# Own-row projections of a hybrid encoder step: 80 rows in three row blocks and four column groups of TensorE

**Profiler page.** One profiled execution on the slowest core, in us unless ns is written; L12 is line 12 of the kernel. 1 busy time (PEld: TensorE's weight loads), 2 busy tenths in 40 slices (PEclk: granted clock), 3 DMA queues, 4 the chain that ended last, 5 costly groups with the idle time before them and its releaser, 6 DMA issues.

```text
span 488.7 us, 6292 instructions; the slowest of 8 cores (483.4 to 488.7 us)
## 1 busy us (share of the span) xinstructions
PE 442.9 (91%) x2131; PEld 305.5 (63%) x2131; DVE 265.5 (54%) x577; ACT 243.0 (50%) x431; POOL 247.5 (51%) x227
## 2 busy tenths in 40 slices
PE   3999999999998799798978999999999999998983
PEld 3687867868755578587867888334545555544541
DVE  1686798582458235575588321311243654756884
ACT  4636788953742743643343525042256445344652
POOL 1365777733424245375665814100157777837732
PEclk9999999999999999799998999999999999998997
DMA  7986331210234224412133212699998979788800
GB/s 208 318 237 230 116 127 46 86 43 2 88 110 149 86 87 104 154 45 87 48 111 145 86 44 71 229 306 316 347 294 302 318 222 349 262 302 267 308 0 25
DMA packets 23767, 81.54 MB, mean 167 GB/s; under 512 B 3118, under 2 KB 4006, under 8 KB 23608
## 3 DMA queue, kind: packets, MB, share of 16 engines
q1 hardware_dynamic: 22722, 78.38, 49.1%
q0 software_dynamic: 800, 2.74, 1.5%
q10 hardware_dynamic: 214, 0.03, 0.0%
HBM read 78.34 MB, written 2.80 MB: 166 GB/s over the span
## 4 chain that ended last, share of the span: by engine, by line
PE 64%; DVE 17%; ACT 8%; issue 6%; DMA 4%; ACTq 0%; DVEq 0%
PE pg L769 46%; PE pm L769 14%; DMA t_last_raw<-in_weights_dram 3%; ACT t_tmp L1651 2%; DVE t_uv L1262 2%; DVE t_WL L1171 2%; ACT L1651 2%; DVE t_more_WL L1171 2%; ACT t_WH L1651 1%; PE pm L992 1%; DMA t_kvT<-in_x_dram 1%; DVE t_uv L1255 1%; DVE t_ug L1255 1%; DVE t_tmp L1502 1%; DMA t_raw<-in_weights_dram 1%
## 5 line engine op out<-in xcount | busy, mean ns | idle before, releaser
L2041 POOL TENSOR_TENSOR t_WL<-t_raw,t_WH 128x512 fp32r<-128x512 f32 (+1 forms) x56 | 98.9, 1778 | 113.2 <-ACT t_WH L1651 112.9
L769 PEld LDWEIGHTS pm<-t_tmp 128*128 128x128 f32 x344 | 48.6, 193 | 16.9 <-issue 7.3
L769 PE MATMUL pm<-t_tmp 128*128 128x128 f32 x344 | 53.2, 280 | 4.8 <-ACT t_tmp L1651 4.8
L1651 ACT ACTIVATE t_tmp<-pm 128x512 f32<-128x512 f32 (+1 forms) x52 | 27.5, 531 | 49.3 <-PE pm L992 29.3
L1651 ACT ACTIVATE t_WH<-t_raw 128x512 fp32r<-128x512 f32 (+2 forms) x59 | 46.3, 806 | 10.8 <-PE pg L769 7.9
L769 PE MATMUL pg<-t_XH,t_WH 128*128 128x512 f32 (+1 forms) x120 | 50.4, 420 | 0.9 <-DVE t_XL L1164 0.8
L769 PE MATMUL pg<-t_XL,t_WH 128*128 128x512 f32 (+1 forms) x120 | 46.9, 391 | 0.0
L2147 POOL TENSOR_TENSOR t_tmp<-t_tmp,t_lev 128x256 f32<-128x256 f32 x40 | 30.4, 769 | 27.5 <-PE pm L992 12.6
L769 PE MATMUL pg<-t_XH,t_WL 128*128 128x512 f32 x112 | 43.8, 391 | 0.0
L1651 ACT ACT_TABLE_LOAD x27 | 34.6, 1283 | 1.7 <-PEq L2299 1.3
L1512 DVE SCALAR_TENSOR_TENSOR t_tmp<-pm,t_tmp 128x256 f32<-128x256 f32 x32 | 13.6, 424 | 39.0 <-PE pm L769 38.1
(11 more groups left out here) (355 smaller groups left out, 1019.0 us busy)
## 6 DMA issues: line engine op xcount, KB each, us to landing
t_raw<-in_weights_dram SPq DMA_DIRECT2D x76, 512.0 KB, 5.2
t_more_raw<-in_weights_dram SPq DMA_DIRECT2D x30, 512.0 KB, 6.2
t_last_raw<-in_weights_dram SPq DMA_DIRECT2D x28, 512.0 KB, 6.9
t_kvT<-in_x_dram SPq DMA_DIRECT2D x4, 512.0 KB, 7.6
t_tmp<-in_mem_prompt_dram SPq DMA_DIRECT2D x1, 1024.0 KB, 12.5
t_memT<-in_mem_cols_dram SPq DMA_DIRECT2D x1, 1024.0 KB, 15.7
t_Kn<-in_cache_mem_k_dram SPq DMA_DIRECT2D x1, 1024.0 KB, 7.4
t_Vn<-in_cache_mem_v_dram SPq DMA_DIRECT2D x1, 1024.0 KB, 9.8
```

Source lines behind the costliest of these rows:

```text
L769: return pe.matmul(out, lhsT, rhs, start=start, stop=stop)
L1651: return act.activation(out, in_, fn, **kw)
L2041: q = pool.tensor_tensor(low_of(n)[:, m], buffer(n)[:, m], high_of(n)[:, m].bitcast(F32), ALU.subtract)
```

**Starting point.**

| | before |
|---|---|
| median time of 2 runs | 490.68 us (490.27 to 491.1) |
| time of the profiled execution | 490.42 us |
| span of its slowest core | 488.7 us (the eight cores: 483.4 to 488.7) |
| TensorE matmuls busy | 442.9 us, 91% of the span, 2131 instructions |
| TensorE weight loads busy | 305.5 us, 63% |
| VectorE / ScalarE / GpSimd busy | 265.5 / 243.0 / 247.5 us |
| chain that ended last | PE 64%, DVE 17%, ACT 8%, issue 6%, DMA 4% |

**Computes.**

```python
proj = rmsnorm(x) @ w_in                 # [L, 1024] @ [1024, 3592], float32
a_qkv, a_z, a_b, a_a, b_x, b_gate, c_q, c_f, c_i, c_g = split(proj)
qkv, a_conv_new = causal_dwconv(a_qkv, a_conv_prev, a_conv_w)   # width 4
q, k, v = split(silu(qkv))               # q: 4 heads of 128
o_a, a_s_new = gated_delta_rule(l2norm(q), l2norm(k), v, g, beta, a_s)
o_a = rmsnorm(o_a) * silu(a_z)
y_b = rg_lru(b_x) * gelu(b_gate)
o_c = hgrn2(silu(c_q), ...) * silu(c_g)
x += concat[o_a, y_b, o_c] @ w_out       # then memory attention and a ConvFFN
```

**Patch.** For the three groups q, `bg_cq` and z a part becomes twelve products. The 80 rows are cut in blocks of 32, 32 and 16, and the 512 columns in four quarters; a block of rows is stationary in each of four column groups of the array, and each group gets its own quarter of the columns. The result lies in PSUM as 128 partitions (quarter x row of the block) by 3 x 128. ScalarE copies 128x384 in place of 80x512. The turn is two 128x128 transposes and a product that picks the 16 rows of each quarter. VectorE takes the result in two copies each time; q's is put together in `pre_m` ahead of the taps. The state's rows for q are now added by VectorE after the first tap, so that their load and the selection matrix go; the store of q's last three rows is four DMAs, one for each quarter.

```diff
+COL_TILED = ("q", "bg_cq", "z")
+TOP, REST = 64, N - 64
...
-                    sp.dma_start(rows_q[N:N + PRE, :], state_a_conv[0, 0][:, 0:WIDE]).then_inc(own_loaded, 16)
...
+                elif kind in COL_TILED:
+                    w = by_k(buffer(n), kind)[:, k, :]
+                    for r in range(3):
+                        own = XO[:, kk, 32 * r:min(32 * r + 32, N)]
+                        for j in range(4):
+                            o = bank(BANK[g])[32 * j:32 * j + own.shape[1], P * r:P * r + P]
+                            q = mm(o, own, w[:, P * j:P * j + P], begins and r == 0, ends, within=r > 0)
...
+                if kind in COL_TILED:
+                    rows = rows_q if kind == "q" else rows_m
+                    for t in range(2):
+                        pe.transpose(to[:, t * P:t * P + P], rows[:, t * P:t * P + P], ident[:])
+                    mm(to[:, 256:256 + 4 * REST], rows[:, 256:384], heads(ident[:])[:, :, 0:REST]).then_inc(*turn_pe.did(g, "t"))
+                    return
                 for j in range(COLS[kind] // P):
                     c = slice(j * P, (j + 1) * P)
-                    if kind == "q":
-                        q = mm(to[:, j * P:j * P + N], rows_q[0:N + PRE, c], turn_q[0:N + PRE, :])
...
                 elif kind == "bg_cq":
                     v.wait_ge(const_ready, CONSTS)
-                    v.tensor_copy(cqT[:, :, FROM:P], pre[:, 2:4, 0:N])
-                    v.tensor_copy(gateT[:], pre[:, 0:2, 0:N]).then_inc(*post_dve.did(g, "evac"))
+                    for x, to in enumerate((gateT, cqT[:, :, FROM:P])):
+                        lo, hi = turned_parts(g, slice(2 * x, 2 * x + 2))
+                        v.tensor_copy(to[:, :, 0:TOP].rearrange("p h (r i) -> p h r i", r=2), lo)
+                        q = v.tensor_copy(to[:, :, TOP:N], hi)
+                    q.then_inc(*post_dve.did(g, "evac"))
...
+            def turned_parts(g, blocks):
+
+                lo = turn_bank(g)[:, 0:256].rearrange("p (r j i) -> p j r i", r=2, j=4)[:, blocks]
+                hi = turn_bank(g)[:, 256:256 + 4 * REST].rearrange("p (j i) -> p j i", j=4)[:, blocks]
+                return lo, hi
...
-                pre = heads(turn_bank(g))
+                pre = pre_m[:, 0, 0:HEADS * N].rearrange("p (h i) -> p h i", i=N)
+                if j == 0:
+                    lo, hi = turned_parts(g, slice(0, 4))
+                    v.tensor_copy(pre[:, :, 0:TOP].rearrange("p h (r i) -> p h r i", r=2), lo)
+                    v.tensor_copy(pre[:, :, TOP:N], hi).then_inc(*tap_dve.did(0, "pre"))
+                    settle(tap_dve)
                 for b in range(4):
...
+                if j == 0:
+                    settle(tap_dve)
+                    settle(past_dve)
+                    o = qT4[:, :, INJ - O0:INJ - O0 + PRE]
+                    v.tensor_tensor(o, o, past[:, 0, :, 0:HEADS].rearrange("p t h -> p h t"), ALU.add).then_inc(*tap_dve.did(0, "state"))
...
+                if kind in COL_TILED:
+                    f(to[:, 0:384], bank(BANK[g])[:, 0:384], ACT.Copy).then_inc(*rows_act.did(g, "rows"))
+                    if kind == "q":
+                        act.wait_ge(*rows_act.at(g, "rows"))
+                        for j in range(4):
+                            at = 32 * j + REST
+                            act.dma_start(a_conv_out[:, P * j:P * j + P], rows_q[at - PRE:at, 256:384]).then_inc(stored, 16)
+                    return
                 f(to[0:nt, 0:COLS[kind]], bank(BANK[g])[0:nt, 0:COLS[kind]], ACT.Identity, scale=rstd_col[0:nt, s:s + 1] if s else 1.0)\
                     .then_inc(*rows_act.did(g, "rows"))
-                if kind == "q":
-                    act.wait_ge(*rows_act.at(g, "rows"))
-                    act.dma_start(a_conv_out[:, 0:WIDE], rows_q[N - PRE:N, :]).then_inc(stored, 16)
```

More of the change, by code:

```diff
@@ L377, in build @@
         lev = sb("lev", [P, LEVELS, P])
-        turn_q = sb("turn_q", [P, N])
         turn_f = sb("turn_f", [P, W])
@@ L609, in build @@
         past_dve = Steps(sem("past_dve"), [(x, ["j0", "m1", "j1", "m2", "j2"]) for x in "ab"])
-        tap_dve = Steps(sem("tap_dve"), [(0, [f"tap{j}" for j in range(4)])])
+        tap_dve = Steps(sem("tap_dve"), [(0, ["pre", "tap0", "state", "tap1", "tap2", "tap3"])])
         for kind in ("gates", "w_q", "bg_cq", "z", "c_g"):
@@ L692, in build @@
         block = ctx.enter_context(nc.Block())
-        STATES, ALL_STORES = 4, 1 + 5 + 2 * len(STORE_ROWS)
-        EARLY_CONSTS, ZEROS, CONSTS, STATE_READY, LATE_READY = 7, 12, 43, 16 * 2, 16
+        STATES, ALL_STORES = 4, 4 + 5 + 2 * len(STORE_ROWS)
+        EARLY_CONSTS, ZEROS, CONSTS, STATE_READY, LATE_READY = 7, 12, 40, 16 * 2, 16
         @block.sync
@@ L767, in _, with mm @@
         def _(pe):
-            def mm(out, lhsT, rhs, start=True, stop=True):
-                return pe.matmul(out, lhsT, rhs, start=start, stop=stop)
+            def mm(out, lhsT, rhs, start=True, stop=True, within=False):
+                return pe.matmul(out, lhsT, rhs, start=start, stop=stop, skip_group_check=within)
             def part(g, n, k):
@@ L850, in turn @@
                 pe.wait_ge(*rows_act.at(g, "rows"))
-                if kind == "q":
-                    pe.wait_ge(own_loaded, 16 * 2)
-                    pe.wait_ge(const_ready, CONSTS)
                 if kind == "bg_cq":
@@ L863, in turn @@
                 to = turn_bank(g)
+                if kind in COL_TILED:
[4 more added lines that the diff above has]
+                    return
                 for j in range(COLS[kind] // P):
                     c = slice(j * P, (j + 1) * P)
-                    if kind == "q":
-                        q = mm(to[:, j * P:j * P + N], rows_q[0:N + PRE, c], turn_q[0:N + PRE, :])
-                    elif kind == "up":
+                    if kind == "up":
                         q = mm(to[:, j * P:j * P + W], rows_f[0:W + HALO, i % 2, c], turn_f[0:W + HALO, :])
@@ L871, in turn @@
                         q = pe.transpose(to[:, j * P:j * P + W], rows_a[0:W, i, c], ident[0:W, 0:W])
-                    elif kind in ("z", "c_g"):
-                        at = (j + (HEADS if kind == "c_g" else 0)) * N
+                    elif kind == "c_g":
+                        at = (j + HEADS) * N
                         q = pe.transpose(to[:, at:at + N], rows_m[0:N, c], ident[0:N, 0:N])
@@ L1234, in turned @@
                     v.wait_ge(const_ready, CONSTS)
-                    v.tensor_copy(cqT[:, :, FROM:P], pre[:, 2:4, 0:N])
-                    v.tensor_copy(gateT[:], pre[:, 0:2, 0:N]).then_inc(*post_dve.did(g, "evac"))
[L1237 to L1240, removed]
-                    v.wait_ge(*turn_pe.at(G_OF[("c_g", 0)], "t"))
-                    v.tensor_copy(to[:], turn_bank(g)[:, at:at + to.shape[1] * N].rearrange("p (h i) -> p h i", i=N)).then_inc(*post_dve.did(g, "evac"))
+                    for x, to in enumerate((gateT, cqT[:, :, FROM:P])):
[3 more added lines that the diff above has]
+                    q.then_inc(*post_dve.did(g, "evac"))
+                elif kind == "z":
+                    v.wait_ge(*rgy_dve.at(0, "y"))
+                    v.wait_ge(*turn_pe.at(G_OF[("c_g", 0)], "t"))
+                    lo, hi = turned_parts(g, slice(0, 4))
+                    v.tensor_copy(zT[:, :, 0:TOP].rearrange("p h (r i) -> p h r i", r=2), lo)
+                    v.tensor_copy(zT[:, :, TOP:N], hi).then_inc(*post_dve.did(g, "evac"))
+                elif kind == "c_g":
+                    v.tensor_copy(cgT[:], turn_bank(g)[:, HEADS * N:6 * N].rearrange("p (h i) -> p h i", i=N)).then_inc(*post_dve.did(g, "evac"))
                 else:
@@ L1281, in res @@
                 v.wait_ge(slot_done, LAST_SLOT[g] + 1)
-                v.wait_ge(own_loaded, 16 * 2)
+                v.wait_ge(own_loaded, 16)
                 o = x_tok[:, b * WIDE:(b + 1) * WIDE]
@@ L1824, in l2sq @@
                     act.wait_ge(*post_act.at(G_OF[("q", 0)], "silu"))
-                    act.wait_ge(stored, 16)
+                    act.wait_ge(stored, 16 * 4)
                     f(rows_q[:], l2_of(4), ACT.Square).then_inc(*l2_act.did(4, "sq"))
@@ L2082, in turning @@
                 link(pool.memset(cqT[:, :, 0:FROM], 0.0))
-                for m, n, first, taps in ((turn_q, N, INJ - N0, PRE), (turn_f, W, INJ - W0, HALO)):
+                for m, n, first, taps in ((turn_f, W, INJ - W0, HALO),):
                     link(pool.memset(m[:], 0.0))
```

**Effect.** Run time went up by 0.93%.

| | before | after |
|---|---|---|
| median time | 490.35 us (10 runs) | 495.47 us (11 runs, 494.1 to 496.45) |
| ratio, 95% interval | | 1.0093 [1.0071, 1.0116] |
| time of the profiled execution | 490.42 us | 495.92 us |
| span of its slowest core | 488.7 us | 493.9 us |

The changed kernel is 0.9% slower, about 4.6 us by the ratio, which is not that of the two medians (these are 5.1 us apart). The time lies in the predicted range (485.0 to 502.0), but the forecast was 490.0 us, no change, and the loss is clear of the noise.

What follows compares the result with a forecast made beforehand. TensorE was taken to bound the stage from 122 to 176 us; -3.0 + 1.5 + 1.5 + 0.6 - 1.0 came near zero, so 490.0 us was predicted, range 485.0 to 502.0.

Steps and rivals of the forecast that it cites:

- cheaper slots: Own-row products on TensorE: a slot falls 0.20 us to 0.66, saving 3.0 us over the 15 slots on the path.
- the change-over: TensorE's array changes between whole and four parts twice a slot: perhaps 0.1 us in all, 1.5 us on the path.
- shorter turns: Turns of the own-row results: shorter by some 0.5 us a time, giving back about 1 us.
- the extra work: Added on ScalarE and VectorE: up to 1.5 us for three store issues, some 0.6 us for two copies.
- four column groups work at once: In a slot on TensorE: if the four groups run at once, it takes 3 x 0.22 = 0.66 us.
- about 15 of the 24 slots on the path: TensorE's own-row slots, 122 to 176 us: about 15 lie on the path; others run while VectorE or ScalarE finishes last.
- the stores: Three more store issues on ScalarE, 0.51 us each, where ScalarE is on the path: up to 1.5 us.
- the copies: Two copies on VectorE ahead of q's taps, whose sets take 0.83 us each: some 0.6 us added.

**Why the prediction missed.**

The kernel became 0.9% slower (ratio 1.0093 [1.0071, 1.0116]) where no change was forecast. The main cause is the work that the change adds on ScalarE and VectorE around q's turn: three more store issues, two copies ahead of the taps, an addition, and split copies of the gates' group and z. Put alone into the kernel before, with its slots (the parts of the own-row products) and turns as they were, this work made it 0.79% slower (1.0079 [1.0057, 1.0102]), and the stage from the first own-row slot to the copy of c_g's rows took 70.4 us, as long as in the changed kernel (70.2; before 67.2; medians of the cores in one profile each). The forecast had this work in its sum, but set cheaper slots (3.0 us, less 1.5 for the change-over) and shorter turns (1.0 us) against it. That gain failed to come, and the half clock that followed the extra work was not in the sum at all. The second cause is a side effect of the diff: with the selection matrix gone, later tiles lie 320 bytes lower in SBUF. That alone, in the kernel before, cost 0.34% (1.0034 [1.0020, 1.0048]). The two sum to 1.13%, which agrees with the measured 0.93% within the intervals. This does not clear the column-group slots and the new turns altogether: with an unused tile of 320 bytes in the matrix's place, so without the second cause, the changed kernel was 1.17% slower (1.0117 [1.0096, 1.0137]), 0.38% more than the extra work alone made of the kernel before, with intervals that just overlap. By one route nothing is left for them, by the other some 0.4%; that stays open.

Point by point:

- That four column groups work at once was right. The 24 matmuls of a slot start every 0.0257 us and stream in 0.62 us; 0.66 was predicted. The Trainium skill, page "TensorE: Matmul & The Clock Gate", section "Wait — 56ns, not 53.3ns?", puts the smallest distance between matmul starts at about 25 ns; the 25.7 ns here lie just above it. But a quarter of the 0.11 us between 128-column matmuls on the whole array is 0.027 us too, so which of the two sets the pace is not shown.
- Mis-sized: the change between the whole array and four parts, taken as 0.1 us a slot, a guess that no row of the trace before gave. The way from the matmul ahead of a slot to the second one behind it is 1.209 us; less two usual steps of 0.11 us and the stream of 0.62 that leaves 0.37 us. So a slot costs 0.13 us more than before (1.077), and not 0.10 less. The Trainium skill, page "TensorEngine Tiling (Array Packing)", section "Key Properties", says that changing the tiling mode drains TensorE; the 0.37 us around each lone slot, paid once by two in a row, fit that, though no row shows a drain as such.
- Wrong in kind: about 15 of the 24 slots on the path, each passing its difference on to the end. The chain of waits before shows 12 on the slowest core, and the end did not follow their cost. With the slots laid two by two in TensorE's order the cost, counted with the matmuls on either side, goes from 1.209 us for a lone slot to 1.863 for two, below the 1.935 of the kernel before in the same order; yet the changed kernel in pairs stays 0.84% behind that control (1.0068 against 0.9984). There too the extra work delays the hand-over from VectorE, by 1.6 us from q's copy to the transpose that waits (12.5 against 10.9, median of the cores).
- The size of the extra work was about right: 1.5 us for the stores and 0.6 for the copies were predicted, together 2.1, and 1.6 us were measured on the path with the work alone (12.42 us against 10.82 from q's copy to the transpose that waits). The stores were 0.9 of it (2.00 us against 1.07 from q's copy to ScalarE's next activation), as the three further issues took 0.26 to 0.35 us each and not 0.51. The gain of 1 us from shorter turns hardly came: q's turn fell from 0.85 to 0.54 us, and the gates' group's rose from 0.28 to 0.39.
- Missing from the sum, put at nothing without a reason: what follows when TensorE waits longer. In the changed kernel it stood idle for 2.07 us in one wait ahead of 152.4 us, where the same wait was 0.73 us before; then its clock was 1.2 GHz, half of full, from 153.9 to 160.7 us. Over the stage TensorE spent 8.1 us at half clock in the mean of the cores, before 3.0, and with the extra work alone 6.4. The price is read inside the run before: the one core whose clock did not fall between the copies of the gates' group's rows and z's needed 25.1 us for that stretch, the seven with 3.4 us at half clock 26.5 to 27.2, most of them 26.8. So half a microsecond went for each one at half clock, 0.5 x (6.4 - 3.0) = 1.7 us with the extra work alone; with its 1.6 us on the path that makes 3.3, and its stage grew by 3.2. For the changed kernel the same sum, 1.6 + 0.5 x (8.1 - 3.0), gives 4.2 against 3.7 in the mean of the cores, so it is rough, and it leaves the slots out.
- Missing too: the placement. No row of the changed part shows it; it slowed some 230 wide products, ahead of the changed part, from 227.5 to 233.3 ns each.

Two runs don't fit a plain sum, and this stays open. With the 320 bytes put back, the changed kernel's products were fast again and its first slot started 1.3 us earlier, but the time was 1.0117 [1.0096, 1.0137]. With three of the four stores left out, the stretch from q's copy to the gates' group's was 1.3 us shorter and the next one 2.9 us longer, at 1.0121 [1.0104, 1.0139]. In both profiles TensorE spent more of the stretch up to z's copy at half clock, 4.7 and 6.6 us in the mean of the cores against 3.5 in the changed kernel as it is. Taking one cost away moved the half clock elsewhere, and what decides where it falls was not settled. Nor was it tried how much of the time each part of the extra work costs, or why the lower addresses slow the products.

**What to carry to other kernels.**

A packed form of a product has to be priced with its way in and out and with all that its layout demands of the other engines: here the stream was 28% shorter than the 0.86 us before, but a lone slot was dearer, a pair cheaper, and the copies and stores around it alone made most of the loss. Here 1.6 us more on the path ahead of TensorE's wait went with 3.4 us more at half clock, worth another 1.7 us, so the granted clock of the stages behind belongs in the sum. A diff that adds or drops a tile can move every later one: compare the pace of products that it doesn't touch before looking for reasons in those that it does.

**What the runs showed of the hardware.**

- Moving XH, XL and the tiles behind them down by 320 bytes in each partition, with the same instructions, set the distance between the wide float32r products that stream XH and XL to 233.3 in place of 227.5 ns, the same on all eight cores; with the bytes put back in the changed kernel it was 227.5 again.
- Between the whole array and four column groups a lone slot pays 0.37 us, and two slots in a row pay about that once: 1.863 us, with the matmuls on either side, against 2 x 1.077 - 0.22 = 1.93 for the same work on the whole array.
- Four DMA issues in a row on ScalarE's queue took 1.44 to 1.52 us in all, some 0.5 for the first and 0.26 to 0.35 for each of the others, and its next activation started only behind them.
